# A decoder layer's feed-forward: the up projection as seven block products for eight, in two phases

### What does this kernel compute?

```python
def conv_ffn(x, conv_s0, w_up, w_conv, b_conv, w_down):
    t = x.shape[1]
    u = x @ w_up                          # (t, 2048) @ (2048, 2 * 5632)
    u_ext = jnp.concatenate([conv_s0.astype(u.dtype), u], axis=1)
    c = b_conv
    for j in range(CONV_W):
        c = c + w_conv[j] * u_ext[:, j:j + t]
    a, val = jnp.split(c, 2, axis=-1)
    y = (jax.nn.silu(a) * val) @ w_down   # (t, 5632) @ (5632, 2048)
    return y, u_ext[:, t:]
...
    h = x + jnp.concatenate([o_a, o_b], axis=-1) @ w_out
    f, conv_new = conv_ffn(rms_norm(h, g_ffn_norm), conv_s0, w_up, w_conv, b_conv, w_down)
    return h + f, s_a, k_buf, v_buf, conv_new
```

### Which lines change?

Rows of a weight pair (one gate tile, one value tile, 2048 x 256) are cut into two halves of eight row tiles, the tokens into their two halves, and the resulting 2 x 2 x 2 block product is done by the Winograd form of Strassen's scheme: seven products of 24 matmuls for eight. Seven forms of the normalized-by-gain activations are made once; each pair needs four sums of weight blocks (two on VectorE, two on GpSimd), seven splits of 128 x 1024, four PSUM banks copied to SBUF by ScalarE in the midst of the accumulation, and sums on VectorE; GpSimd multiplies three of the four output parts by the inverse RMS. The up projection runs through all 44 pairs first and stores its activations to DRAM, the residual is stored there as well, and the down projection follows in six groups of 4 and 5 x 8 row tiles.

```diff
@@ sync: weights of a pair, activations back from DRAM
+        def load_pair(q, qc, it=None):
+            src = [w_cols(w_up, q * P + s * DFF) for s in range(2)]
+            if qc >= 2:
+                sp.wait_ge(wf_lo, at(FORMS * (qc - 1), it, FORMS * LOOPED))
...
+        def load_acts(slot, t, n):
+            sp.dma_start(ACTF[slot][:, :, :], ACTS[t:t + n].rearrange("k p t -> p k t")).then_inc(act_in[slot], 16)
@@ tensor
-                for kt in range(KT):
-                    w = slice(kt * P, (kt + 1) * P)
...
+        def product(i, qc, it=None):
+            n = FORMS * qc + i
+            into = [ALPHA, GAMMA, ALPHA, GAMMA, ALPHA, BETA, ALPHA][i][qc % 2]
+            pe.wait_ge(wf_lo, at(n + 1, it, FORMS * LOOPED))
+            if i == 0 and qc >= 2:
+                pe.wait_ge(evicted, at(4 * (qc - 1), it, 4 * LOOPED))
+            if i in (2, 3, 4, 6):
+                pe.wait_ge(snapped, at(4 * qc + {2: 1, 3: 2, 4: 3, 6: 4}[i], it, 4 * LOOPED))
+            for k in range(HK):
+                if it is None and qc == 0 and k % 4 == 0:
+                    pe.wait_ge(form_lo, 2 * i + k // 4 + 1)
+                w = slice(k * P, (k + 1) * P)
+                pe.matmul(into[:, 0:HALF], ring(WH, n)[:, w], HI[i][:, k, :], start=k == 0 and i in (0, 1, 5), stop=False, skip_group_check=True)
+                pe.matmul(into[:, 0:HALF], ring(WH, n)[:, w], LO[i][:, k, :], start=False, stop=False, skip_group_check=True)
+                ins = pe.matmul(into[:, 0:HALF], ring(WL, n)[:, w], HI[i][:, k, :], start=False, stop=k == HK - 1, skip_group_check=True)
+            ins.then_inc(product_done, 1)
...
+        with pe.Fori(0, (PAIRS - GT) // LOOPED) as it:
+            for j in range(LOOPED):
+                pair(GT + j, it)
...
+        with pe.Fori(0, (GROUPS - 2) // 2) as it:
             for p in range(2):
...
+                for i in range(DOWN_UNITS):
+                    down(DOWN0 + DOWN_UNITS * p + i, 1 + p, i, it)
@@ scalar
+        def weight_hi(i, qc, it=None):
+            n = FORMS * qc + i
...
+            if n >= 4:
+                act.wait_ge(product_done, at(n - 3, it, FORMS * LOOPED))
...
+            act.activation(ring(WH, n), weight_block(qc % 2, *BLOCK_OF[i]), ACT.Copy).then_inc(wf_hi, 1)
+        def snap(i, qc, it=None):
...
+            act.activation(dst[:, :], src[qc % 2][:, 0:HALF], ACT.Copy).then_inc(snapped, 1)
@@ vector
+        def weight_lo(i, qc, it=None):
...
+            dve.tensor_tensor(ring(WL, n), weight_block(qc % 2, *BLOCK_OF[i]), ring(WH, n).bitcast(F32), ALU.subtract).then_inc(wf_lo, 1)
+        def add(i, qc, it=None):
...
+            dve.tensor_tensor(dst, dst, weight_block(b, k2, s2), ALU.add).then_inc(added_late if i % 2 else added, 1)
...
+        def segment(q, qc, it=None):
+            back = (q - 1, qc - 1, it)
+            weight_lo(0, qc, it)
+            add(0, qc, it)
+            if it is not None or qc >= 2:
+                multiply(qc - 2, it)
+            evict(0, qc - 1, it)
+            weight_lo(1, qc, it)
+            evict(1, qc - 1, it)
+            add(2, qc, it)
...
+            weight_lo(2, qc, it)
+            evict(2, qc - 1, it)
+            weight_lo(3, qc, it)
+            evict(3, qc - 1, it)
+            weight_lo(4, qc, it)
+            taps(1, *back)
+            weight_lo(5, qc, it)
+            taps(0, *back)
+            weight_lo(6, qc, it)
@@ gpsimd
+        def late_add(i, qc, it=None):
...
+            dst = weight_block(qc % 2, 0, 1 - i)
+            pool.tensor_tensor(dst, dst, weight_block(qc % 2, 1, 1 - i), ALU.add).then_inc(added_late, 1)
...
+            def times(ap, t, n, like=lambda v: v):
+                pool.wait_ge(evicted, at(4 * qc + n, it, 4 * LOOPED))
+                alone()
+                return pool.tensor_tensor(ap, ap, like(RN[:, t]), ALU.mult)
...
+            times(UV[:, 2:2 + HALF], slice(0, HALF), 1).then_inc(scaled_u, 1)
+            own.mark(times(UV[:, 2 + HALF:2 + SEQ], slice(HALF, SEQ), 2))
+            times(sample_rows(UV), slice(SEQ, T), 2, samples).then_inc(scaled_u, 1)
+            times(UA[:, 2:2 + HALF], slice(0, HALF), 3).then_inc(scaled_u, 1)
+            if nxt:
+                late_add(1, qc + 1, it)
```

More of the change, by code:

```diff
@@ L37 @@
 NG = FT // GT
+HK = KT // 2
+PAIRS = FT
+FORMS = 7
+LOOPED = 8
+DG = 8
 PAST = 2048
@@ L187, in build @@
     OR = KD
[L190 to L194, removed]
+    BLOCK = HK * HALF * 4
+    HI = [place(f"form_high{i}", [P, HK, HALF], F32R, i * BLOCK)[0] for i in range(FORMS)]
+    o = FORMS * BLOCK
     UW = 2 + SEQ + NB * 6
     CW = UW - 2
-    UA, o = place("u_gate", [P, UW], F32, o)
-    UV, o = place("u_value", [P, UW], F32, o)
     CA, o = place("conv_gate", [P, CW], F32, o)
     CV, o = place("conv_value", [P, CW], F32, o)
+    S1, o = place("sum_1", [P, HALF], F32, o)
+    S5, o = place("sum_5", [P, HALF], F32, o)
+    S2, o = place("sum_2", [P, HALF], F32, o)
+    assert o <= o_hb
+    HBR, _ = place("residual_low", [P, KT * T], F32R, o_hb)
+    EF, EL = [None] * 3, [None] * 3
+    o = o_scr
+    for i in range(2):
+        EL[i], _ = place(f"extra_low{i}", [P, HK, HALF], F32R, o)
+        EF[i], o = place(f"extra{i}", [P, HK, HALF], F32, o)
+    o_ci = o
+    CI, CO = [None, None], [None, None]
+    CI[0], o = place("conv_in0", [P, 2, GT, 16], F32, o)
+    CI[1], o = place("conv_in1", [P, 2, GT, 16], F32, o)
+    CO[0], o = place("conv_out0", [P, 2, GT, 18], F32, o)
+    CO[1], o = place("conv_out1", [P, 2, GT, 18], F32, o)
+    SQ, r = place("squares", [P, T], F32, o_ci)
+    assert r <= o
+    WC, o = place("w_conv", [P, 3, 2 * FT], F32, o)
+    BC, o = place("b_conv", [P, 2 * FT], F32, o)
+    assert o <= o_la
     XR = [None, None]
@@ L295, in build, with used_by @@
     SQUARED = (0, 0, 2, 5, 7)
+    LO, HX = form_blocks(HBR, EL), form_blocks(HB, EF)
+    ALPHA, GAMMA, BETA = bank[0:2], bank[2:4], bank[4:6]
+    DBANK = [bank[i] for i in (6, 7, 0, 2, 4, 1, 3, 5)]
+    UP_USED = PAIRS * FORMS
+    def used_by(c):
+        return 8 * (c + 1) if c < DOWN0 else 2 * KT + 4 * (c - DOWN0 + 1)
+    BLOCK_OF = [(0, 0), (0, 0), (0, 0), (1, 1), (0, 1), (1, 0), (0, 0)]
+    NEEDS = [0, 1, 2, 0, 1, 0, 2]
+    H, ACTS = (nc.dram_tensor(n, s, F32, kind="Internal").ap() for n, s in (("hidden", [KT, P, T]), ("activations", [FT, P, T])))
     MIX_ORDER, READY = [*range(8, KT), *range(8)], KT - 2
@@ L425, in down_units @@
[L425 to L450, removed]
@@ new lines, in load_history @@
+        def load_history(g, gc, it=None):
+            src = cin[:, :, bass.ds(g * GT, GT), :] if it is not None else cin[:, :, g * GT:(g + 1) * GT, :]
+            if gc:
+                sp.wait_ge(hist_done, at(GT * (gc - 1) + 1, it, LOOPED))
+            sp.dma_start(CI[gc % 2][:, :, :, :], src).then_inc(ci_in[gc % 2], 16)
+        load_pair(0, 0)
+        load_pair(1, 1)
+        sp.wait_ge(acc_done, 1 + KT)
+        load_history(0, 0)
+        load_pair(2, 2)
+        load_pair(3, 3)
+        with sp.Fori(0, (PAIRS - GT) // LOOPED) as it:
+            n = 0
+            for j in range(LOOPED):
+                if j % GT == 0:
+                    load_history(it * 2 + (1 + j // GT), 1 + j // GT, it)
+                load_pair(it * LOOPED + (GT + j), GT + j, it)
+                for _ in range(4 if j % 2 else 3):
+                    copy_cache(n // COPIES, it + 3, n % COPIES)
+                    n += 1
+            assert n == 2 * COPIES
@@ new lines, in _ @@
+        last = FORMS * (PAIRS - 1)
+        sp.wait_ge(wf_lo, last)
+        load_down(0, 0, GT, 0, 512)
+        load_down(1, 0, GT, 512, 512)
+        sp.wait_ge(act_stored, 16 * (GT + DG))
+        sp.wait_ge(product_done, last + 1)
+        load_acts(0, 0, GT)
+        for b in range(2):
+            sp.wait_ge(h_stored[b], 16 * HK)
+        sp.wait_ge(product_done, last + 2)
+        load_h(0)
+        load_h(1)
+        sp.wait_ge(product_done, last + 4)
+        load_acts(1, GT, DG)
+        sp.wait_ge(product_done, last + 7)
@@ new lines, in _ @@
+        load_h(2)
+        load_h(3)
+        load_down(2, 0, GT, 1024, 512)
+        load_down(3, 0, GT, 1536, 512)
+        for g in range(1, GROUPS):
+            for i in range(DOWN_UNITS):
+                load_down(DOWN0 + DOWN_UNITS * (g - 1) + i, GT + DG * (g - 1), DG, i * 256, 256)
+                if i == 2 and g < GROUPS - 1:
+                    if g == 1:
+                        sp.wait_ge(prod_done, 2 * PAIRS)
+                    sp.wait_ge(fhalf_done, 2 * KT * g)
+                    sp.wait_ge(act_stored, 16 * (GT + DG * (g + 1)))
+                    load_acts(1 + g % 2, GT + DG * g, DG)
@@ L778, in _ @@
[L778 to L785, removed]
-            for p in range(2):
[L787 to L791, removed]
@@ new lines, in pair, with down @@
+        def pair(qc, it=None):
+            for i in range(FORMS):
+                product(i, qc, it)
+        for i in range(FORMS):
+            product(i, 0)
+            if i == 2:
```

(293 more changed lines are left out.)

355 lines of the change are left out of this document (172 added, 183 removed).

### What did one profiled run look like?

One profiled execution on the slowest core, in us unless ns is written; L12 is line 12 of the kernel. 1 busy time (PEld: TensorE's weight loads), 2 busy tenths in 40 slices (PEclk: granted clock), 3 DMA queues, 4 the chain that ended last, 5 costly groups with the idle time before them and its releaser, 6 DMA issues.

```text
span 2676.8 us, 50797 instructions
## 1 busy us (share of the span) xinstructions
PE 2595.2 (97%) x21056; PEld 2529.2 (94%) x21056; DVE 1171.6 (44%) x1929; ACT 676.6 (25%) x716; POOL 126.3 (5%) x311
## 2 busy tenths in 40 slices
PE   7999999999998999999999999999999999999996
PEld 7989888999998999999999999999999999999996
DVE  5433233345345225445453444444453444344454
ACT  4222122322333213222221212122222222122222
POOL 0100000000000110000000000000000000000003
PEclk9999999999999999999999999999999999999998
DMA  6757665654654973444443444335433544445332
GB/s 190 248 182 251 213 229 189 200 169 157 215 164 130 304 246 84 124 149 165 133 148 122 159 146 150 126 125 186 149 131 120 178 136 147 126 137 174 125 123 82
DMA packets 365756, 436.98 MB, mean 163 GB/s; under 512 B 15281, under 2 KB 327025, under 8 KB 357361
## 3 DMA queue, kind: packets, MB, share of 16 engines
q1 hardware_dynamic: 359120, 412.79, 47.0%
q0 software_dynamic: 6432, 21.21, 2.2%
HBM read 419.52 MB, written 148.40 MB: 212 GB/s over the span
## 4 chain that ended last, share of the span: by engine, by line
PE 95%; DVE 3%; issue 1%; ACT 0%; DMA 0%; POOL 0%; DVEq 0%; SPq 0%; ACTq 0%; POOLq 0%
PE bPA L464 7%; PE bPB L464 7%; PE bPA L465 7%; PE bPA L466 7%; PE bPB L466 7%; PE bPB L465 7%; PE bT L464 5%; PE bT L465 5%; PE bT L466 5%; PE bSA L464 3%; PE bSA L465 3%; PE bSA L466 3%; PE bZ L466 2%; PE bSB L465 2%; PE bO L464 2%; PE bO L465 2%
## 5 line engine op out<-in xcount | busy, mean ns | idle before, releaser
L1040 DVE TENSOR_TENSOR w_low<-w_raw,w_high 128x2048 fp32r<-128x2048 f32 x196 | 448.9, 2290 | 256.0 <-ACT w_high L811 245.3
L811 ACT ACTIVATE w_high<-w_raw 128x2048 fp32r<-128x2048 f32 x195 | 371.8, 1907 | 455.6 <-PE bPB L466 455.6
L464 PE MATMUL bPA<-x_high,w_high 128*128 128x272 f32 x1376 | 410.0, 298 | 22.1 <-DVE w_low L1040 10.7
L464 PE MATMUL bPB<-x_high,w_high 128*128 128x272 f32 x1376 | 399.2, 290 | 0.0
L465 PE MATMUL bPA<-x_low,w_high 128*128 128x272 f32 x1376 | 399.0, 290 | 0.0
L466 PE MATMUL bPA<-x_high,w_low 128*128 128x272 f32 x1376 | 399.0, 290 | 0.0
L465 PE MATMUL bPB<-x_low,w_high 128*128 128x272 f32 x1376 | 397.3, 289 | 0.0
L466 PE MATMUL bPB<-x_high,w_low 128*128 128x272 f32 x1376 | 396.5, 288 | 0.0
L464 PEld LDWEIGHTS bPA<-x_high,w_high 128*128 128x128 f32 x1376 | 262.6, 191 | 33.9 <-issue 23.2
L464 PEld LDWEIGHTS bPB<-x_high,w_high 128*128 128x128 f32 x1376 | 259.5, 189 | 9.0 <-issue 8.6
L465 PEld LDWEIGHTS bPA<-x_low,w_high 128*128 128x128 f32 x1376 | 262.5, 191 | 1.9 <-issue 1.9
(11 more groups left out here) (338 smaller groups left out, 5568.0 us busy)
## 6 DMA issues: line engine op xcount, KB each, us to landing
w_raw<-in_w_up SPq DMA_DIRECT2D x88, 1024.0 KB, 5.8
out_v_sample<-in_cache_swa_v SPq DMA_DIRECT2D x112, 584.0 KB, 6.6
out_k_sample<-in_cache_swa_k SPq DMA_DIRECT2D x112, 584.0 KB, 6.5
w_raw<-in_w_in SPq DMA_DIRECT2D x48, 1024.0 KB, 6.9
w_raw<-in_w_down SPq DMA_DIRECT2D x44, 1024.0 KB, 5.2
cache_set<-in_k_sets SPq DMA_DIRECT2D x16, 1792.0 KB, 9.3
cache_set<-in_v_sets SPq DMA_DIRECT2D x16, 1792.0 KB, 7.7
w_raw<-in_w_out SPq DMA_DIRECT2D x16, 1024.0 KB, 8.7
```

The source lines that it names most:

```text
L464: pe.matmul(out, w_h, x_h, start=first, stop=False)
L811: act.activation(WH[c % 2][:, :], RAW[c % 2][:, :], ACT.Copy).then_inc(hi_done, 1)
L1040: dve.tensor_tensor(WL[c % 2][:, :], RAW[c % 2][:, :], WH[c % 2][:, :].bitcast(F32), ALU.subtract).then_inc(lo_done, 1)
```

### What were the times without the change?

| | before |
|---|---|
| median of 3 runs | 2677.16 us |
| the profiled execution: time, span | 2678.37 us, 2676.8 us |
| busy: PE, DVE, ACT, POOL | 97%, 44%, 25%, 5% of the span |
| the chain that ended last | PE 95%, DVE 3%, issue 1% |
| matmuls | 21056 |
| feed-forward | about 1034 to 2652 us |
| granted TensorE clock over the span | 0.985 |

### What was predicted before the run?

The prediction took TensorE to bound the kernel before, and VectorE, taking turns with GpSimd, to set the pace after: 2677 - 39 + 15, near 2650 us. It gave 2645 us, between 2555 and 2715.

### What happened to the run time?

Change in run time: -2.6%.

The changed kernel takes 2607.29 us (median of 4 runs, 2605.5 to 2608.71) against 2677.2 us: a ratio of 0.9739, 95% interval 0.9722 to 0.9756, or 70 us less. The prediction was 2645 us, between 2555 and 2715: the side was right, but a gain of 32 us was forecast and 70 us came.

The account below looks back on a forecast made before the run.

Parts of the forecast that it names:

- TensorE's saving, 132 us (24.1 to 21.1 us a pair): Up projection: 168 matmuls a pair instead of 192 remove 1056 matmuls, 132 us, if nothing else becomes the limit.
- VectorE's own work fits into a pair, 17 us of 21.1: Up pair: VectorE's splits, sums, convolution steps, product and evictions take 17 us, within TensorE's 21.1.
- GpSimd and VectorE take turns: Up pair: GpSimd's sums and VectorE operations reading two SBUF operands block one another; held somewhat likelier than free overlap (2560 us).
- What the turns cost, 23.2 us a pair: Up pair: VectorE's 14 to 15.6 us plus GpSimd's 8.7 set the pace; 23.2 taken, gaining 39 us on 43 pairs.
- 15 us more for the first pair and for the beginnings of passes: First pair's forms cost 6 to 8 us beyond TensorE's need; one or two more loop beginnings, each 4.5 us idle; together 15.
- The way to a slower kernel, 25 us a pair with every handover paid: Up pairs: turns cost every handover as well, a pair takes 25 us, time 2731 us; chance of slower 0.28.

### Why it came to 70 us, and where the prediction went wrong

The measured outcome has one cause and one loss. The cause: TensorE does 168 matmuls for a pair of up columns (one gate tile, one value tile) in place of 192, and a pair takes 22.5 us in place of 24.1. On 44 pairs that is 70 us, the whole measured gain. The loss: at TensorE's pace 168 matmuls take 21.1 us, and the gain would be 132 us; it isn't, because the two weight sums that GpSimd makes for each pair read SBUF and hold VectorE up, and VectorE then sets the pace of 22.5 us. With the two sums moved to VectorE and nothing else changed, a pair took 21.1 us and the kernel 2572.0 us, 35 us less than the changed kernel. With the up loop, five passes of eight pairs, written out in both, the move was worth 46 us (2589.4 to 2543.9).

The last figure is 134 us less than the 2678.2 us that the kernel before took beside it. That this is so near to 132 is in part chance: writing the loop out also removes stops of TensorE at the beginnings of passes, which the kernel before still has (eight stops, 17.1 us together), and the first pair costs more than before. The kernel before was not run with its loop written out.

Point by point:

- **TensorE's saving, 132 us (24.1 to 21.1 us a pair).** Right: where nothing held TensorE up, pairs took 21.1 us.
- **VectorE's own work fits into a pair, 17 us of 21.1.** Right: in the kernel with fills in place of GpSimd's sums, the same work kept VectorE busy for 16.4 us of a pair, and even with all four sums on it (19.4 us) it kept up with TensorE at 21.1 us.
- **GpSimd and VectorE take turns.** Right in kind. In the changed kernel the difference of two SBUF sums is listed with 2602 ns and the first convolution step with 2777; with the GpSimd sums replaced by fills of the same length, which read nothing, they are listed with 403 and 796. The Trainium skill (SBUF — State Buffer, section Who interferes with whom) says that a VectorE instruction with two SBUF inputs contends with a GpSimd instruction that reads SBUF, not with one that only writes; these four numbers agree with it. The forecast gave this only a somewhat better chance, because in the kernel before the two were said never to meet. They met once. Between the output projection and the feed-forward a GpSimd sum ran from 1031.67 to 1033.01 us:

```profile
1031.67 1.34 POOL L1498 TENSOR_TENSOR square_sum<-square_sum,squares 128x544 f32<-128x544 f32 x1 [10.64 <-ACT squares L955]
```

At 1032.00 VectorE began the first of sixteen low parts of the activations, which read two operands from SBUF. It took 1597 ns, where the median of the sixteen is 775 (least, median and greatest length, first and last start):

```profile
L1320 DVE SCALAR_TENSOR_TENSOR x_low<-residual,g_ffn,x_high x16: 773/775/1597, 1032.0 to 1043.3; 128x544 fp32r<-128x544 f32 x16
```

It ended at 1033.60, about one undisturbed length after the GpSimd sum. So the trace before had a row that spoke for turns.
- **What the turns cost, 23.2 us a pair.** This is the first step that failed, by its size: measured 22.5; on 44 pairs 0.7 us is 31 us. The forecast put all of GpSimd's 8.7 us on top of 14 to 15.6 us of VectorE (the sum is 22.7 to 24.3, not 23 to 24.5 as written). VectorE paid only for the two sums, 2.2 and 2.0 us a pair; its splits and sums of weights listed the same beside GpSimd's sums as beside fills (1.2 to 1.3 us). The rest of GpSimd's work was largely not paid by VectorE; part of it made GpSimd wait (its 272-column products list 1606 and 1481 ns, where the kernel with fills lists 661 and 664), and GpSimd has time to wait. On the other side the forecast had no term for some 2 us a pair in which VectorE waits for the high parts of ScalarE, which wait for VectorE's own sums or stand in ScalarE's queue behind other work. A pair of VectorE is 16.4 us of its own work, 4.2 held up and some 2 of waits: that 23.2 came as near to 22.5 as it did is partly luck, as 4.5 us too much for the turns stood against these 2 us and 1 to 2 us of VectorE's work left out of the sum.
- **15 us more for the first pair and for the beginnings of passes.** The second step that failed, again a size: measured about -2. From the end of the output projection to the last matmul, all that is not pairs or down matmuls (44 pairs at 24.1 or 22.5 us, 4224 matmuls at 0.1255) was 32 us before and 30 us after. The first pairs did cost: TensorE stood 6.1 us ahead of its first product (3.9 before), 3.7 us within the first pair and 6.4 us in the second. But where VectorE sets the pace, TensorE's stop at the beginning of a pass hides beneath it: all pairs of the loop that exceeded 22.5 us did so by some 6.5 us together, where the same loop, with TensorE setting the pace, lost 32. Written out, the changed kernel gained 18 us, more than these 6.5, because every pair became 0.24 us shorter as well; why is not shown.

The two steps are 31 and 17 us, together 48; the forecast's sum, 2653 us (given as near 2650, and as 2645 in the end), lies 46 us above the measured 2607. The way to a slower kernel, 25 us a pair with every handover paid, did not occur.

### What carries over to other kernels?

Work moved to GpSimd isn't free for VectorE when both read SBUF: price it by the length of the GpSimd operation at each place where VectorE has an operation with two SBUF inputs due, and compare that with doing it on VectorE (here 4.2 us lost against some 3 us of own work: VectorE is busy for 19.4 us of a pair with all four sums and for 16.4 with two). Look for it in the length of one group against another of the same shape, not in waits: the blocked time is listed as busy. And when a saving makes another engine the pace-setter, stops of the old one hide beneath it; they came back here, 32 us, when that engine was relieved.

### What did the hardware show that was not expected?

- A held-up VectorE instruction has no idle time ahead of it; its listed length grows, 0.40 to 2.60 us and 0.80 to 2.78 us. VectorE's 60% busy share of the changed kernel contains this.
- GpSimd is held up in the same way: a sum of 1024 columns took 2.48 us when it began in the last 0.3 us of a VectorE split and 3.38 when a split had just begun. Which of its operations pays depends on what it meets: a 272-column product listed 0.66 us in the kernel with fills and 1.6 us in the changed kernel, a 240-column one 1.58 and 0.61.
- The beginning of a pass of the loop cost TensorE up to 8.7 us beyond a pair's 21.1 (one pair of 29.8 us) where TensorE set the pace. At another, TensorE stood for 6.0 us and then ran its matmuls 0.23 us apart for 5.6 us, at a granted clock of 0.50, the lower of its two levels (1.2 GHz), before the records show 0.125 again. This stop ended with an eviction of VectorE; what made the beginning long is not shown. With the loop written out the trace shows no wait of TensorE in the pairs after the first two.
